# Expert routing in a two-layer decoder trunk: slot numbers by rounding, some weights held until the first gather, two more dummy matmuls, and a first pair that starts on the first turned chunk

**Profile.** The page is one execution under the profiler, slowest core; times in us unless marked ns, Lnnn a source line. Parts: engine busy times, 40 slices in busy tenths (PEclk is TensorE's granted clock), DMA queues, the critical chain, the costliest instruction groups (busy, mean ns, idle before and its releaser), DMA issues.

```text
span 1155.6 us, 14848 instructions
## 1 busy us (share of the span) xinstructions
PE 1055.2 (91%) x5590; PEld 661.3 (57%) x5590; DVE 560.0 (48%) x1319; ACT 291.0 (25%) x506; POOL 117.9 (10%) x163
## 2 busy tenths in 40 slices
PE   6999999998599999988799999998985999999873
PEld 5888888887233333333488987787862433333321
DVE  3872575556633333333855444426566333333337
ACT  3443213123111111112232333323420222111110
POOL 5010000000212211111000000000002111111110
PEclk8999999999899999999899999999998999999987
DMA  8355333287889999998522422221598899999944
GB/s 210 108 120 100 73 73 109 73 308 291 346 289 420 421 419 418 419 417 321 225 68 80 145 74 73 74 73 37 207 364 311 319 421 420 418 420 419 416 195 203
DMA packets 91192, 285.93 MB, mean 247 GB/s; under 512 B 12968, under 2 KB 29368, under 8 KB 81264
## 3 DMA queue, kind: packets, MB, share of 16 engines
q1 hardware_dynamic: 75376, 234.91, 55.1%
q10 hardware_dynamic: 4896, 31.46, 6.6%
q0 software_dynamic: 10848, 18.61, 4.7%
HBM read 281.77 MB, written 23.08 MB: 264 GB/s over the span
## 4 chain that ended last, share of the span: by engine, by line
PE 58%; SPq 19%; DMA 8%; DVE 8%; ACT 4%; issue 2%; ACTq 0%; POOLq 0%; DVEq 0%; POOL 0%
PE bank L1701 15%; SPq L449 15%; PE bank L2038 13%; PE bank L1908 8%; DMA wgu<-in_w_up 5%; PE bank L1936 4%; SPq L454 3%; PE bank L1928 2%; PE bank L1719 2%; PE bank L1805 2%; PE bank L1790 1%; DMA y<-y_rows 1%; PE bank L1728 1%; PE bank L1892 1%; PE bank L2106 1%
## 5 line engine op out<-in xcount | busy, mean ns | idle before, releaser
L1908 PE MATMUL bank<-wgu,xgt 128*64 128x512 f32 x992 | 227.9, 594 | 20.6 <-DMA wgu<-in_w_up 17.2
L1908 PEld LDWEIGHTS bank<-wgu,xgt 128*64 128x64 f32 x992 | 73.8, 137 | 160.3 <-issue 138.0
L1002 DVE TENSOR_TENSOR wl<-raw,wh 128x2048 fp32r<-128x2048 f32 x37 | 84.8, 2291 | 131.0 <-ACT wh L706 131.0
L1936 PE MATMUL bank<-wd,htt 128*64 128x512 f32 x496 | 116.9, 599 | 0.0
L706 ACT ACTIVATE wh<-raw 128x2048 fp32r<-128x2048 f32 x37 | 70.8, 1913 | 154.6 <-PE bank L1701 100.3
L1386 DVE TENSOR_TENSOR hh<-sg,bank 128x256 f32<-128x256 f32 x32 | 13.5, 422 | 157.7 <-ACT sg L857 157.7
L1391 DVE COPY yt<-bank 128x512 f32<-128x512 f32 x32 | 22.1, 692 | 138.4 <-PE bank L1936 138.4
L1936 PEld LDWEIGHTS bank<-wd,htt 128*64 128x64 f32 x496 | 33.8, 137 | 79.1 <-issue 77.5
L857 ACT ACTIVATE sg<-bank 128x256 f32<-128x256 f32 x32 | 12.3, 384 | 209.6 <-PE bank L1908 209.6
L2038 PE MATMUL bank<-xt_hi,wh 128*128 128x512 f32 x160 | 63.5, 397 | 0.6 <-DVE qg L1520 0.6
L2038 PE MATMUL bank<-xt_lo,wh 128*128 128x512 f32 x160 | 62.4, 390 | 0.0
(11 more groups left out here) (353 smaller groups left out, 1888.7 us busy)
## 6 DMA issues: line engine op xcount, KB each, us to landing
wgu<-in_w_gate SPq DMA_DIRECT2D x124, 512.0 KB, 13.0
wgu<-in_w_up SPq DMA_DIRECT2D x124, 512.0 KB, 15.2
wd<-in_w_down SPq DMA_DIRECT2D x36, 1024.0 KB, 15.0
wd<-in_w_down ACTq DMA_DIRECT2D x26, 1024.0 KB, 8.9
raw<-in_w_in_even SPq DMA_DIRECT2D x15, 1024.0 KB, 7.9
raw<-in_w_in_odd SPq DMA_DIRECT2D x28, 512.0 KB, 4.3
y<-y_rows SPq DMA_DIRECT2D x8, 1024.0 KB, 8.1
h<-in_x SPq DMA_DIRECT2D x8, 512.0 KB, 4.8
```

Source lines behind the costliest of these rows:

```text
L1002: dve.tensor_tensor(wl[slot][:, :, :], raw_of(u, slot)[:, :, :], wh[slot][:, :, :], ALU.subtract)\
L1908: ins = pe.matmul(bank[2][B * b:B * (b + 1), :], xgt[:, k, B * b:B * (b + 1)], w, start=(k == 0), stop=(k == KT - 1))
L1936: ins = pe.matmul(bank[5 + n][B * b:B * (b + 1), :], htt[:, k, B * b:B * (b + 1)], w[:, n * 512:(n + 1) * 512], start=False, stop=(k == 1))
```

**Old kernel.**

| | us |
|---|---|
| median of 3 runs | 1157.03 |
| profiled execution | 1157.32 |
| its span in the trace | 1155.6 |
| TensorE busy | 1055.2 (91%) |
| VectorE busy | 560.0 (48%) |
| first gate/up matmul of layer 0, layer 1 | 316.52, 888.88 |
| first layer: slot lists' matmuls begin | 307.24 |
| second layer: dummies behind them, eight passes | 6.00 from 880.30 |

**Computes.**

```python
def route(h, router_w, router_bias):
    N = h.shape[0]
    aff = jax.nn.sigmoid((h @ router_w).astype(jnp.float32))
    sel = (aff + router_bias.astype(jnp.float32)).reshape(N, N_GROUPS, EXPERTS_PER_GROUP)
    grp_score = jnp.sum(lax.top_k(sel, 2)[0], -1)
    g_best = jnp.argmax(grp_score, -1)
    in_grp = jnp.take_along_axis(sel, g_best[:, None, None], axis=1)[:, 0]
    _, local = lax.top_k(in_grp, TOP_K)
    expert_idx = g_best[:, None] * EXPERTS_PER_GROUP + local
    ...

# each expert, on the rows that were sent to it
ys = (silu(xs @ w_gate[e]) * (xs @ w_up[e])) @ w_down[e]
```

**Change tried.** Five things change. Overflow blocks and tile numbers are found by adding and taking off a large constant, which rounds, in place of compares, integer casts and shifts; slots are counted from -63.5, so that rounding falls on the right multiple. Two casts of indices go. In layer 0 half of buffer 2, and in layer 1 the down weights of buffer 1, as well as `wgx` in both, are asked for only when the first gather has landed. One dummy is added before the first turn and one behind it. The first pair's matmuls wait for each turned chunk instead of for all. (Some semaphores are merged as well; the waits keep their meaning.)

```diff
@@ SyncE, layer 0 and layer 1
             load_gate_up(0, 1, (2, 3))
+            sp.wait_ge(xg_in[0][0], 16)
             load_gate_up(0, 2, (4,))
             load_extra(0)
...
-            load_pair(1, 1, (2, 3))
+            load_gate_up(1, 1, (2, 3))
+            sp.wait_ge(xg_in[1][0], 16)
+            load_down(1, 1, (2, 3))
             load_extra(1)
@@ ScalarE, experts: keep_rows
                     for k in range(4):
                         ins = act.activation(xgt[:, k, :], bank[0][:, k * P:(k + 1) * P], ACT.Identity,
                                              scale=lnt[:, l, 0, k:k + 1], bias=lnt[:, l, 1, k:k + 1])
+                        if isinstance(q, int) and q == 0 and k < 3:
+                            ins.then_inc(xgt_first, 1)
@@ VectorE, slot_terms (once, early)
-                dve.tensor_copy(row_bf[:, :], row128[:, :])
+                dve.tensor_scalar(row_bf[:, :], row128[:, :], MID, None, ALU.subtract)
+                dve.tensor_scalar(e64c[:, :], e64[:, :], MID, None, ALU.subtract)
+                dve.tensor_scalar(tile_at[:, :], row128[:, 0:NCOL], float(P), None, ALU.mult)
@@ VectorE, route
-                link(dve.tensor_copy(gif[:, :], gi[:, :, 0]))
...
-                link(dve.tensor_copy(ef[:, :, :], i8[:, :, 0:2].rearrange("p t c -> p c t")))
...
-                link(dve.tensor_tensor(cm[:, :, :], bank[5][:, P:P + E, None].to_broadcast([P, E, 8]),
-                                       thr[:, None, :].to_broadcast([P, E, 8]), ALU.is_gt))
-                link(dve.tensor_reduce(nb[:, :], cm[:, :, :], AX.X, ALU.add))
-                link(dve.tensor_scalar(nb[:, :], nb[:, :], 1.0, 0.0, ALU.subtract, ALU.max))
-                link(dve.tensor_tensor_scan(ov_end[:, :], one[:, 0:1].to_broadcast([P, E]), nb[:, :], 0.0,
-                                            ALU.mult, ALU.add))
-
-                link(dve.tensor_tensor(ov_at[:, :], ov_end[:, :], nb[:, :], ALU.subtract))
-                link(dve.tensor_scalar(ov_at[:, :], ov_at[:, :], float(B), float(B * (E - 1)), ALU.mult, ALU.add))
-                link(dve.tensor_tensor(ov_at[:, :], ov_at[:, :], e64[:, :], ALU.subtract))
+                link(dve.tensor_scalar(nb[:, :], bank[5][:, P:P + E], 1.0, B / 2 + 0.5, ALU.max, ALU.subtract))
+                link(dve.tensor_scalar(nb[:, :], nb[:, :], TO_64, TO_64 + B, ALU.add, ALU.subtract))
+                dve.tensor_tensor(pos[:, :, :], rank, e64c[:, None, :].to_broadcast([P, NT, E]), ALU.add)
+                link(dve.tensor_tensor_scan(ov_at[:, 1:E + 1], one[:, 0:1].to_broadcast([P, E]), nb[:, :],
+                                            float(B * (E - 1)), ALU.mult, ALU.add))
...
-                for c in range(2):
-                    ins = dve.tensor_tensor(t1[:, c, :, :], oh[:, c, :, :], pos[:, :, :], ALU.mult)
-                link(ins)
+                link(dve.tensor_tensor(t1[:, :, :, :].rearrange("p c t e -> p c (t e)"),
+                                       oh[:, :, :, :].rearrange("p c t e -> p c (t e)"),
+                                       pos[:, :, :].rearrange("p t e -> p (t e)")[:, None, :].to_broadcast([P, 2, NT * E]),
+                                       ALU.mult))
                 link(dve.tensor_reduce(dest[:, :], t1[:, :, :, :].rearrange("p c t e -> p (c t) e"), AX.X, ALU.add))
-                link(dve.tensor_copy(di[:, :], dest[:, :]))
-                link(dve.tensor_scalar(di[:, :], di[:, :], 7, None, ALU.arith_shift_right))
-                link(dve.tensor_copy(pf[:, :], di[:, :]))
-                link(dve.scalar_tensor_tensor(rm[:, :], pf[:, :], -float(P), dest[:, :], ALU.mult, ALU.add))
+                link(dve.tensor_scalar(pf[:, :], dest[:, :], TO_128, TO_128, ALU.add, ALU.subtract))
+                link(dve.tensor_tensor(rm[:, :], dest[:, :], pf[:, :], ALU.subtract))
... (behind the slot lists, ahead of the block table:)
+                link(dve.tensor_tensor(ov_end[:, :], ov_at[:, 1:E + 1], e64[:, :], ALU.add))
+                link(dve.tensor_scalar(ov_end[:, :], ov_end[:, :], float(B * (E - 2)), 1.0 / B, ALU.subtract, ALU.mult))
@@ TensorE, experts
-                keep_warm(4)
+                keep_warm(5)
...
                 def gate_up(q, s, loaded, first, extra=False):
                     pe.wait_ge(wgu_in[l][s][0], loaded)
-                    pe.wait_ge(xgt_a[l], q + 1)
-                    pe.wait_ge(xgt_d[l], q + 1)
                     if not first:
+                        pe.wait_ge(xgt_a[l], q + 1)
+                        pe.wait_ge(xgt_d[l], q + 1)
                         pe.wait_ge(hh_ready[l], q)
                     for k in range(KT):
+                        if first and k < 3:
+                            pe.wait_ge(xgt_first, 3 * l + k + 1)
+                        if first and k == 3:
+                            pe.wait_ge(xgt_a[l], 1)
+                        if first and k == 4:
+                            pe.wait_ge(xgt_d[l], 1)
...
                 pe.wait_ge(xg_in[l][0], 16)
                 turn(0, 0)
+                keep_warm(1)
```

More of the change, by code:

```diff
@@ L87, in trunk @@
     BIG = 1e30
+    TO_64, TO_128 = 1.5 * 2 ** 29, 1.5 * 2 ** 30
+    MID = 63.5
     C = 512
@@ L136, in trunk @@
         row128 = const.take("row128", [P, P], f32)
-        thr = const.take("thr", [P, 8], f32)
         e64 = const.take("e64", [P, E], f32)
+        e64c = const.take("e64c", [P, E], f32)
+        tile_at = const.take("tile_at", [P, NCOL], f32)
         dst_of = const.take("dst_of", [P, 2, NT], f32)
@@ L243, in trunk @@
         t1 = z.take("t1", [P, 2, NT, E], f32)
-        cm = z.take("cm", [P, E, 8], f32)
         pos = z.take("pos", [P, NT, E], f32)
@@ L248, in trunk @@
         ov_end = z.take("ov_end", [P, E], f32)
-        ov_at = z.take("ov_at", [P, E], f32)
+        ov_at = z.take("ov_at", [P, E + 1], f32)
         aff = z.take("aff", [P, NT, E], f32)
@@ L254, in trunk @@
         gi = z.take("gi", [P, NT, 8], u32)
-        gif = z.take("gif", [P, NT], f32)
         pen = z.take("pen", [P, NT, 4], f32)
@@ L258, in trunk @@
         i8 = z.take("i8", [P, NT, 8], u32)
-        ef = z.take("ef", [P, 2, NT], f32)
         oh = z.take("oh", [P, 2, NT, E], f32)
@@ L269, in trunk @@
         dest = z.take("dest", [P, 8], f32)
-        di = z.take("di", [P, 8], i32)
         pf = z.take("pf", [P, 8], f32)
@@ L322, in trunk @@
         kept = [sem(f"even_bank_kept{i}") for i in range(4)]
-        m_out, mb_sb, uc_sb, en_sb = (sem(s) for s in
-            ("m_rows_stored", "m_rows_broadcast", "u_cols_ready", "exp_neg_m_ready"))
+        m_rows, uc_sb, en_sb = (sem(s) for s in ("m_rows_stored_and_broadcast", "u_cols_ready", "exp_neg_m_ready"))
+        M_STORED, M_BROADCAST = 16, 32
         s_ready, d_ready, pt_ready, o_ready = (sem(s) for s in
@@ L333, in trunk @@
         rows_out, xg_clear = sem("h_rows_stored"), sem("xg_cleared")
+        xgt_first = sem("first_xgt_parts")
         xg_in = [[sem(f"rows_gathered{l}{i}") for i in range(3)] for l in range(2)]
@@ L342, in trunk @@
         wd_in = [[sem(f"down_in{l}{i}") for i in range(3)] for l in range(2)]
-        wdx_in, wgx_in, xs_scaled, xs_ready = ([sem(f"{s}{l}") for l in range(2)] for s in
-            ("extra_down_in", "extra_gate_up_in", "residual_rows_scaled", "residual_rows_ready"))
+        wdx_in, wgx_in, moe_done = (sem(s) for s in ("extra_down_in", "extra_gate_up_in", "moe_done"))
+        xs_scaled, xs_ready = ([sem(f"{s}{l}") for l in range(2)] for s in
+            ("residual_rows_scaled", "residual_rows_ready"))
         y_out = [[sem(f"rows_scattered{l}{i}") for i in range(2)] for l in range(2)]
         (xg_tr, xgt_a, xgt_d, gu_done, sg_ready, hh_ready, ht_tr, ht_sb, dn_done, ya_ready,
-         yd_ready, idx_ready, moe_done) = (
+         yd_ready, idx_ready) = (
             [sem(f"{s}{l}") for l in range(2)] for s in
@@ L350, in trunk @@
              "hidden_ready", "hidden_transposed", "hidden_t_ready", "down_done", "y_ready_act",
-             "y_ready_dve", "pool_indices", "moe_done"))
+             "y_ready_dve", "pool_indices"))
         y2_in = [sem(f"y2_in{t}") for t in range(NT)]
@@ L437, in load_extra @@
                     sp.dma_start(wgx[:, i, :, :].rearrange("p k f -> p (k f)"),
-                                 w[l][6:7].rearrange("a (p k) f -> p (a k f)", p=P)).then_inc(wgx_in[l], 16)
+                                 w[l][6:7].rearrange("a (p k) f -> p (a k f)", p=P)).then_inc(wgx_in, 16)
                 sp.wait_ge(xg_in[l][2], 16)
                 sp.dma_start(wdx[:, :, :].rearrange("p k n -> p (k n)"),
-                             w_down[l][7:8].rearrange("a (p k) n -> p (a k n)", p=P)).then_inc(wdx_in[l], 16)
+                             w_down[l][7:8].rearrange("a (p k) n -> p (a k n)", p=P)).then_inc(wdx_in, 16)
             def load_gate_up(l, s, experts, at=0, halves=(0, 1)):
@@ L501, in load_y @@
             def load_y(l):
-                sp.wait_ge(moe_done[l], 1)
+                sp.wait_ge(moe_done, l + 1)
```

(47 more changed lines are left out.)

**Predicted.** The weight stream ends each expert stage, so an earlier first pair pays only by bringing it forward. First matmuls 2.5 and 1.7 us earlier (4.2), less 1 us for spill, leave 3.1 us: 1153.9 us, range 1150.8 to 1157.0.

**After the run.** About level: a run takes 0.47% less time than it did.

The changed kernel takes 1151.64 us (median of 6 runs, 1149.92 to 1153.50) against 1156.24 us for the kernel before in the same comparison: ratio 0.9953, 95% interval 0.9934 to 0.9971, so it is 3.3 to 7.6 us faster. The profiled execution has a span of 1151.6 us (1155.6 before).

The account below looks back on a forecast made before the run.

Parts of the forecast that it names:

- The chain, 2.1 us per layer: VectorE steps from the counts to the first pair: small steps, integer steps and casts go, two products join; 2.1 us per layer.
- The first chunk, about 0.85 us per layer: First pair of each layer: starting on the first turned chunk takes about 0.85 of the 1.70 us wait.
- The dummies, taking back 0.5 and 1.3 us: TensorE before the first turn: added dummies, not the gather, set it, taking back 0.5 us (layer 0), about 1.3 (layer 1).
- The held weights, 1 us off for spill: 4.2 MB of weights per layer move behind the gather, where room nearly suffices; 1 us taken off for what spills over.
- The strongest way to the other side, 1163 us from an idle DMA ahead of the gather: DMA idles 10 us before the gather; each layer loses 5 us, wins 2; kernel takes 1163 us; chance of slower 0.10.

**Why the prediction was right, and where its terms were off.**

The prediction said 1153.9 us (1150.8 to 1157.0), 3.1 us won; measured are 1151.64 us and 4.6 us won (3.3 to 7.6). **The main cause is the shorter chain of VectorE steps ahead of the slot lists**: from affinities (the start of routing) to slot matmuls (which make the lists of tokens) 14.27 us became 12.09 and 12.02 us, and a kernel with the new arithmetic alone already ran at 0.9972 of the time before (interval 0.9953 to 0.9990), against 0.9953 for the whole change. Of the 5.65 us that the way to the first gate/up matmul lost in both layers, the chain is 4.43 us; the start of the first pair on the first chunk adds 1.92 us, and 0.70 us went again between slot matmuls and first turn. That the forecast came as near as it did is in part luck: it had 4.2 us for this way and 1 us of loss for weights, where 5.65 us were won and some 1.6 us were lost in places that it put at nothing.

- *The chain, 2.1 us per layer:* right. 2.18 and 2.25 us went. The two dropped index casts are 0.34 and 0.41 us of it (affinities to the rank matmuls 6.43 us, then 6.09 and 6.02), the slot arithmetic 1.84 us in both (rank matmuls to slot matmuls 7.84 us, then 6.00). What pays is the number of dependent steps: one on 128x32 shows 0.19 us busy, and the next starts 0.21 to 0.23 us after its start. The Trainium skill, Perfetto Trace Analysis, section Optimizing Scalar/DVE Operations, says that each instruction of these engines carries an overhead of data access, and that grouping work into larger operations can improve throughput if the engine is saturated. Here VectorE runs step upon step, and the trace agrees: two products of 128x128 took 0.49 us and one of 128x256 takes 0.43 us.
- *The first chunk, about 0.85 us per layer:* right. Turn to first gate/up fell from 2.86 and 2.74 us to 1.84 us; with the wait for all chunks put back it was 2.86 and 2.74 us again.
- *The dummies, taking back 0.5 and 1.3 us:* mis-sized in layer 1. From slot matmuls to first turn it was 6.42 and 6.25 us before and is 7.14 and 6.23 us now; a kernel with eight passes ahead of the turn in place of ten took 6.67 and 6.00 us. The rows give no 1.3 us: two more passes at 0.43 us are 0.86 us. Even that holds only if the clock rises as late behind the first dummy as before; it rose earlier (3.3 us, before 5.0 us), so that ten passes there took 5.99 us where eight had taken 6.00 us.
- *The held weights, 1 us off for spill:* the direction of the bytes was right (no traffic from 303 to 307 us, 419 GB/s from 320 to 330), the loss isn't seen. Layer 0's stage is 233.94 us against 233.93 before; layer 1's is 234.25 against 235.04. With the holds taken out alone the ratio to the kernel before was 0.9935 (0.9912 to 0.9958), no different from 0.9953. The room behind the gather does take up what moves there: from 313 to 345 us in layer 0, and from 884 to 915 us in layer 1, TensorE waits for no weights. A stage of the same code in layer 1 was 235.04 us in one trace and 232.59 in another, so a cost or a gain of 1 us could hide here.
- *The strongest way to the other side, 1163 us from an idle DMA ahead of the gather:* DMA did stand idle, but the late weights came before TensorE needed them: all its waits for gate and up weights sum to 8.3 and 8.9 us per layer, as against 8.6 us in both before, and most of them fall late in the stage (6.9 us of the 8.3 behind 450 us).
- *What the sum left out:* the way to the first pairs won 5.65 us, the profiled span 4.0 us. About 1.5 us went in layer 1's mixer (295.57 us, then 297.10), whose code is the same, and 1.2 us where the last rows come back for the final norm (first matmul on them to the store of the output: 15.63 us, then 16.86), and 0.2 us on the same way behind layer 0; layer 1's shorter stage gives 0.8 us back, and 0.4 us came from an earlier start of routing in layer 0. TensorE waited 0.47 us for the third block of rows before and 1.85 us now; the kernel with the weights asked for as early as before had 15.63 us there too. The mixer's 1.5 us show in four traces of six (among them each that lacks just one part of the change); the trace before and that of the new arithmetic alone don't. Whether the mixer is short or long goes with the place of a slow stretch of TensorE's clock: in the two short ones (295.57 and 295.60 us) the granted clock is 0.50 for 3 us while the first matmuls run, and the wait for ScalarE behind them is 1.24 us; in the four long ones (297.01 to 297.16 us) the first matmuls run at full clock, the wait is 2.72 us and the slow stretch lies behind it. What decides the place stays open, and with it whether the change has a part in it.

The Trainium skill, DMA: Bandwidth & Descriptors, section Issuing engines are not separate DMA queues, says that transfers from SyncE, ScalarE and GpSimd run on the same 16 DMA engines and interleave. By that a gather asked for amid weights should be slowed, not blocked: with the weights asked for as early as before, the gather was asked for at 308.80 us in a window of 418 GB/s, and its rows were turned at 313.65 us, 4.85 us later; the changed kernel needed 4.93 us (306.82 to 311.75) because of its dummies. In layer 1 the turn that waits for these rows came 4.66 us behind the asking there, and 4.26 us with the new arithmetic alone, where weights flow as well. In the three traces with holds the rows had landed at the latest after 3.44, 3.51 and 3.84 us, when the held weights were asked for. So these few traces show some slowing in layer 1 and none in layer 0 (at the latest after 4.02 to 4.43 us with holds, 4.18 us with the new arithmetic alone).

**What to carry to other kernels.**

Ahead of a stage that a full stream ends, a serial chain still pays one for one as long as that stream's refills start with the chain's end (layer 0's stage took 233.93 us before and 233.94 us after); count its dependent small steps, here 0.2 us each, and take whole steps out by folding constants (rounding by a large addend, a shifted origin). Start the first consumer on the first chunk where an engine delivers chunk by chunk: 1 us each time here, for a few waits. Read a change of half a per cent from segments of the trace between fixed marks, and from several traces, since one stretch of unchanged code can differ by 1.5 us from trace to trace.

**What was not expected of the hardware.**

The clock comes back at different delays behind the same dummies (a dummy is a matmul whose result nobody reads). TensorE's weight loads in layer 1, before and after (start, time; a load each 0.86 us is the lower level of 1.2 GHz, each 0.43 us the upper of 2.4 GHz). Before:

```profile
880.25 0.53 PEld L1636 LDWEIGHTS bank<-dist,ident 128*128 128x128 f32 x2
...
883.85 0.34 PEld L1636 LDWEIGHTS bank<-dist,ident 128*128 128x128 f32 x1 [0.52 <-issue]
884.71 0.33 PEld L1636 LDWEIGHTS bank<-dist,ident 128*128 128x128 f32 x1 [0.52 <-issue]
885.28 0.19 PEld L1636 LDWEIGHTS bank<-dist,ident 128*128 128x128 f32 x1 [0.24 <-issue]
```

Changed:

```profile
876.82 0.53 PEld L1636 LDWEIGHTS bank<-dist,ident 128*128 128x128 f32 x2
...
879.57 0.31 PEld L1636 LDWEIGHTS bank<-dist,ident 128*128 128x128 f32 x1 [0.52 <-issue]
880.12 0.19 PEld L1636 LDWEIGHTS bank<-dist,ident 128*128 128x128 f32 x1 [0.24 <-issue]
880.55 0.19 PEld L1636 LDWEIGHTS bank<-dist,ident 128*128 128x128 f32 x1 [0.24 <-issue]
```

It took 5.0 us from the first dummy before (880.25 to 885.28) and 3.3 us after (876.82 to 880.12); in layer 0 of the changed kernel 5.1 us (304.97 to 310.03). Over both layers of the six traces it is 3.2 to 5.2 us.

In layer 1's mixer the low stretch falls in different places. Windows of the kernel before: half speed while the first matmuls run, which covers part of a wait on ScalarE (1.24 us remain), and full speed for the turn behind the wait (windows, then the timeline's row of the turn):

```profile
571.00:574.00 3.00, 3.00 (x16) 3.00 (x16) 2.86 (x7) 0.00 (x0) 0.00 (x0) 0.50 0.00 0
574.00:578.70 4.70, 3.52 (x28) 3.31 (x27) 3.81 (x17) 1.44 (x2) 0.36 (x2) 0.96 0.00 0
```

```profile
578.75 2.04 PE L1989 MATMUL bank<-ident,h 128*128 128x128 f32 x16 [1.24 <-ACT h L893]
```

The changed kernel runs them at full speed, waits longer, and is slow behind the wait (windows, then the row of the turn, now 3.59 us):

```profile
567.00:571.00 4.00, 3.66 (x30) 3.69 (x31) 3.86 (x8) 0.68 (x2) 0.00 (x0) 1.00 0.00 0
577.00:581.00 4.00, 4.00 (x26) 4.00 (x25) 2.64 (x6) 3.75 (x8) 0.00 (x0) 0.70 0.00 0
```

```profile
576.05 3.59 PE L1996 MATMUL bank<-ident,h 128*128 128x128 f32 x16 [2.72 <-ACT h L897]
```

In all six traces the short mixers have the slow stretch ahead of the wait and the long ones behind it. So a slow stretch seems to cost less where a wait would follow anyhow; that wasn't tried by itself.
